# Splitting the 32 expert places of a hierarchical mixture layer into three sizes instead of two

**Profiler page.** The page is one execution under the profiler, slowest core; times in us unless marked ns, Lnnn a source line. Parts: engine busy times, 40 slices in busy tenths (PEclk is TensorE's granted clock), DMA queues, the critical chain, the costliest instruction groups (busy, mean ns, idle before and its releaser), DMA issues. The chain is left out here.

```text
span 2069.8 us, 16761 instructions
## 1 busy us (share of the span) xinstructions
PE 1796.9 (87%) x5928; PEld 899.4 (43%) x5928; DVE 628.8 (30%) x974; ACT 292.3 (14%) x555; POOL 108.4 (5%) x124
## 2 busy tenths in 40 slices
PE   7999999899776889998789999971699999999970
PEld 3444444334365554444355555540344444444420
DVE  1222148944366660000223433327110100000003
ACT  1111100011311550001111121110010111111110
POOL 1000000000000000000000000003111111111100
PEclk9999999999967999999889999985799999999995
DMA  5010001001000302005100000005499999999956
GB/s 193 21 42 0 21 30 41 30 30 41 10 0 0 143 1 82 21 21 217 70 0 11 21 10 10 10 21 244 154 366 426 415 424 418 417 414 412 416 199 244
DMA packets 43491, 292.21 MB, mean 141 GB/s; under 512 B 5419, under 2 KB 5755, under 8 KB 31138
## 3 DMA queue, kind: packets, MB, share of 16 engines
q1 hardware_dynamic: 32322, 257.53, 31.1%
q0 software_dynamic: 9952, 29.62, 3.8%
q10 hardware_dynamic: 1152, 4.19, 0.5%
HBM read 273.91 MB, written 21.60 MB: 143 GB/s over the span
## 5 line engine op out<-in xcount | busy, mean ns | idle before, releaser
L1737 PE MATMUL psum<-arena 128*128 128x512 f32 (+1 forms) x1024 | 338.2, 596 | 1.3 <-DVE arena L1793 1.3
L387 PE MATMUL psum<-arena 128*128 128x512 f32 x704 | 309.3, 602 | 16.3 <-ACT arena L417 13.4
L1214 PE MATMUL psum<-arena 128*128 128x512 f32 x512 | 226.9, 597 | 2.4 <-DVE arena L1294 1.3
L387 PEld LDWEIGHTS psum<-arena 128*128 128x128 f32 x704 | 135.9, 194 | 188.9 <-issue 170.5
L1737 PEld LDWEIGHTS psum<-arena 128*128 128x128 f32 (+1 forms) x1024 | 132.3, 164 | 184.5 <-issue 182.8
L247 PE MATMUL psum<-arena 128*128 128x512 f32 x384 | 169.2, 600 | 3.9 <-DVE arena L283 3.9
L971 PE MATMUL psum<-arena 128*128 128x512 f32 x384 | 165.0, 592 | 1.6 <-DVEq L104 1.6
L459 DVE SCALAR_TENSOR_TENSOR arena<-arena (+1 forms) x117 | 150.2, 1284 | 17.5 <-issue 13.5
L1214 PEld LDWEIGHTS psum<-arena 128*128 128x128 f32 x512 | 96.3, 192 | 112.8 <-issue 107.6
L247 PEld LDWEIGHTS psum<-arena 128*128 128x128 f32 x384 | 72.9, 192 | 95.6 <-issue 91.6
L971 PEld LDWEIGHTS psum<-arena 128*128 128x128 f32 x384 | 72.9, 190 | 93.1 <-issue 93.1
(11 more groups left out here) (235 smaller groups left out, 1522.7 us busy)
## 6 DMA issues: line engine op xcount, KB each, us to landing
arena<-w_gu SPq DMA_DIRECT2D x64, 2048.0 KB, 11.5
arena<-w_down SPq DMA_DIRECT2D x32, 2048.0 KB, 11.6
arena<-w_feat SPq DMA_DIRECT2D x22, 512.0 KB, 3.3
arena<-x SPq DMA_DIRECT2D x16, 512.0 KB, 3.4
arena<-ca_wkv SPq DMA_DIRECT2D x4, 2048.0 KB, 9.5
arena<-yc SPq DMA_DIRECT2D x8, 1024.0 KB, 15.0
arena<-w_out SPq DMA_DIRECT2D x1, 6144.0 KB, 18.8
arena<-w_tok SPq DMA_DIRECT2D x2, 2048.0 KB, 14.8
```

Source lines behind the costliest of these rows:

```text
L387: ins = pe.matmul(e.PS[:, 2 * j + h, :], W[j][:, k, :], HT[:, k, 512 * h:512 * h + 512], start=k == 0, stop=k == KD - 1)
L1214: ins = pe.matmul(out[:, 512 * h:512 * h + 512], src[:, k, :], w[:, k, 512 * h:512 * h + 512], start=k == 0, stop=k == KD - 1)
L1737: ins = pe.matmul(out, XT[p][:, k, 0:tokens_], WGU[p][:, k, c * EH:(c + 1) * EH], start=k == 0, stop=k == KD - 1)
```

**Old kernel.**

- time, median of 3: 2070.87 us (2070.75 to 2071.43)
- the profiled execution's own time: 2071.52 us, span 2069.8 us
- TensorE busy over the span: 1796.9 us (87%)
- VectorE, ScalarE, GpSimd busy: 628.8, 292.3, 108.4 us
- mean granted clock of TensorE: 0.932
- gate/up matmuls (L1737), both kinds of place: 338.2 us, x1024
- down matmuls, large (L1763) and small (L1758): 112.5 us, x256 and 58.4 us, x256
- token and hidden transposes (L1725, L1746): 28.0 us, x192, for the tokens
- loads of w_gu and w_down: 64 and 32 of 2048 KB, median 11.5 and 11.6 us from issue to landing

**Task.**

```python
def hierarchical_moe(h, wg, bg, we, be, w_gate, w_up, w_down):
    ...
    g_prob = jax.nn.softmax((ht @ wg + bg).astype(jnp.float32), axis=-1)
    g_p, g_idx = lax.top_k(g_prob, 1)
    e_logits = (ht @ we + be).astype(jnp.float32).reshape(t, N_EXPERT_GROUPS, EXPERTS_PER_GROUP)
    e_in = e_logits[jnp.arange(t), g_idx[:, 0]]
    e_p, e_loc = lax.top_k(jax.nn.softmax(e_in, axis=-1), TOP_K)
    gates = g_p * e_p / jnp.sum(e_p, axis=-1, keepdims=True)
    expert = g_idx * EXPERTS_PER_GROUP + e_loc
    ...
    def expert_block(args):
        xb, e = args
        hid = jax.nn.silu(xb @ w_gate[e]) * (xb @ w_up[e])
        return hid @ w_down[e]
    ...
    y = jnp.zeros((t, d), h.dtype).at[tok_s].add(yb[dest] * g_s[:, None].astype(h.dtype))
```

**Modification.** Ranks 0 to 7 keep 128 tokens, ranks 8 to 15 now hold 96, ranks 16 to 31 keep 64. A place of 96 is served in two parts that use the same weights one after the other: 64 tokens over two column tiles, then 32 tokens over four column tiles, whose matmuls are 256 columns wide and whose rows are gathered and scattered as quarter rows. All the pipelines (tokens, hidden, down, gather, scatter) now step by part, 40 in all, while the weight buffers step by place and are released after the last part of a place. The order after the pinned places is small, middle, small, large. The table of tokens is loaded in seven pieces instead of three. The columns of the gate/up weights are interleaved by quarters instead of halves, on the host, so that every part finds gate and up beside each other; the overflow loop follows that layout. The weights of each expert are still loaded once.

```diff
@@ -46,7 +46,7 @@
 NFEAT = 3 * XBC_T + 1
 MAX_BLOCKS = SEQ // P
 MAX_OVER = 20
-PINNED, N_BIG, SMALL = 2, 16, P // 2
+PINNED, N_BIG, N_MID, SMALL = 2, 8, 8, P // 2
 TS = SEQ + P
 SKIP = 1 << 20
...
@@ -1572,9 +1572,10 @@
             v.tensor_scalar(X, X, float(NE - 1), None, ALU.min)
             v.drain()
             v.tensor_scalar(N, N, float(P), float(SMALL), ALU.mult, ALU.add)
-            v.tensor_scalar(B, X, N_BIG - 0.5, float(P - SMALL), ALU.is_lt, ALU.mult)
-            v.drain()
-            op(N, N, B, ALU.add)
+            for n in (N_BIG, N_BIG + N_MID):
+                v.tensor_scalar(B, X, n - 0.5, float(P // 4), ALU.is_lt, ALU.mult)
+                v.drain()
+                op(N, N, B, ALU.add)
             v.scalar_tensor_tensor(N, X, float(TS), N, ALU.mult, ALU.add)
             v.drain()
...
     WGU, WD, at = e.W_gu, e.W_d, e.at_exp
     XT = [A(at + D * p, KD, P) for p in (0, 1)]; at += 2 * D
-    E_ = A(at, 2, EH // 2); at += EH
+    E_ = A(at, 4, P); at += EH
     HID = [A(at + EH * p, EH) for p in (0, 1)]; at += 2 * EH
     HT = [A(at + EH * p, EH // P, P) for p in (0, 1)]; at += 2 * EH
     Y = [A(at + D * p, D) for p in (0, 1)]; at += 2 * D
     assert at <= ARENA, at
     at = AT_HT
     XG = [A(at + D * p, D) for p in (0, 1)]; at += 2 * D
-    IX = A(at, NE, 4); at += NE * 4
+    IX = A(at, NE + N_MID, 4); at += (NE + N_MID) * 4
     assert at <= e.at_LG
     IXI = IX.bitcast(I32)
     S = e.sems("exp", "ix_ld ix_ready xg_ld0 xg_ld1 y_st0 y_st1 xT_psum xT_ready gu_half gu_psum g_silu gu_read "
...
@@ -1610,17 +1612,27 @@
     xg_ld, y_st = (S.xg_ld0, S.xg_ld1), (S.y_st0, S.y_st1)
     PX, PY = e.pair(0), e.pair(3)
     PH = e.PS[:, 0, :]
-    PGU = [e.PS[:, 2 + 2 * p:4 + 2 * p, :] for p in (0, 1)]
-    HE = EH // 2
-    halves = lambda ap: ap.rearrange("(t o) n -> (t o) n", o=1)
+    PGU = [e.pair(1 + p) for p in (0, 1)]
+    rows_of = lambda ap, n: ap.rearrange("r (h n) -> (r h) n", h=n) if n > 1 else ap
     line = list(range(PINNED))
-    large, few = list(range(PINNED, N_BIG)), list(range(N_BIG, NE))
-    while large or few:
-        line += ([few.pop(0)] if few else []) + ([large.pop(0)] if large else [])
-    small = [r >= N_BIG for r in line]
-    h3_rows, yc_rows = e.d.h3.rearrange("r (h n) -> (r h) n", h=2), e.d.yc.rearrange("r (h n) -> (r h) n", h=2)
+    large, mid, few = list(range(PINNED, N_BIG)), list(range(N_BIG, N_BIG + N_MID)), list(range(N_BIG + N_MID, NE))
+    while large or mid or few:
+        for kind in (few, mid, few, large):
+            line += [kind.pop(0)] if kind else []
+    Part = namedtuple("Part", "x rank n ix")
+    parts = []
+    for x, r in enumerate(line):
+        parts.append(Part(x, r, 1 if r < N_BIG else 2, r))
+        if N_BIG <= r < N_BIG + N_MID:
+            parts.append(Part(x, r, 4, NE + r - N_BIG))
+    NP = len(parts)
+    last = {q.x: i for i, q in enumerate(parts)}
+    def fourths(i, ps):
+        return ps[:, 0:2 * EH // parts[i].n].rearrange("p (q s n) -> p q s n", s=2, n=P)
     with nc.Block() as block:
         @block.sync
...
@@ -1632,179 +1644,174 @@
                 p = x % 2
                 number[x] = sp.value_load(e.PERM[0:1, line[x]:line[x] + 1], min_val=0, max_val=NE - 1)
                 for h, (ld, free) in enumerate(((wa_ld, S.gu_half), (wb_ld, S.gu_psum))):
-                    sp.wait_ge(free, x - 1)
+                    sp.wait_ge(free, last[x - 2] + 1)
                     sp.dma_start(WGU[p][:, 4 * h:4 * h + 4, :], e.half_gu(ds(number[x], 1), h)).then_inc(ld[p], 16)
             gate_up(PINNED)
             for x in range(PINNED, NE):
                 if x + 1 < NE:
                     gate_up(x + 1)
-                sp.wait_ge(S.y_psum, x - 1)
+                sp.wait_ge(S.y_psum, last[x - 2] + 1)
                 sp.dma_start(WD[x % 2], e.down_w(ds(number[x], 1))).then_inc(wd_ld[x % 2], 16)
         @block.gpsimd
         def _(g):
...
+            def gather(i):
+                p, q = i % 2, parts[i]
+                if i >= 2:
+                    g.wait_ge(S.xT_psum, i - 1)
+                g.indirect_dma_start(out=XG[p][:, 0:D // q.n], out_offset=None, in_=rows_of(e.d.h3, q.n),
+                                     in_offset=bass.IndirectOffsetOnAxis(ap=IXI[:, q.ix, 0:1], axis=0)).then_inc(xg_ld[p], 16)
+            def scatter(i):
+                p, q = i % 2, parts[i]
+                g.wait_ge(S.y_out, i + 1)
+                g.indirect_dma_start(out=rows_of(e.d.yc, q.n), out_offset=bass.IndirectOffsetOnAxis(ap=IXI[:, q.ix, 1:2], axis=0), in_=Y[p][:, 0:D // q.n],
+                                     in_offset=None, bounds_check=2 * SEQ * q.n - 1, oob_is_err=False).then_inc(y_st[p], 16)
             tab = e.d.tab.rearrange("(x r) c -> r x c", r=TS)
             g.dma_start(IXI[:, 0:N_BIG], tab[0:P, 0:N_BIG]).then_inc(S.ix_ld, 16)
...
+            for h in range(2):
+                g.dma_start(IXI[h * SMALL:(h + 1) * SMALL, N_BIG:NE], tab[0:SMALL, N_BIG:NE]).then_inc(S.ix_ld, 16)
+            for h in range(4):
+                g.dma_start(IXI[h * P // 4:(h + 1) * P // 4, NE:], tab[SMALL:SMALL + P // 4, N_BIG:N_BIG + N_MID]).then_inc(S.ix_ld, 16)
+            g.wait_ge(S.ix_ld, 112)
             gather(0)
             gather(1)
...
+            g.wait_ge(S.ix_ready, 2)
+            for i in range(NP):
+                if i + 2 < NP:
+                    gather(i + 2)
+                if i >= 1:
+                    if i >= 2:
+                        g.wait_ge(y_st[i % 2], 16 * (i // 2))
+                    scatter(i - 1)
+            g.wait_ge(y_st[NP % 2], 16 * (NP // 2))
+            scatter(NP - 1)
+            for p in (0, 1):
+                g.wait_ge(y_st[p], 16 * ((NP + 1 - p) // 2))
         @block.scalar
         def _(act):
...
         @block.tensor
         def _(pe):
...
+            def tokens(i):
+                p = i % 2
+                pe.wait_ge(xg_ld[p], 16 * (i // 2) + 16)
+                if i >= 2:
+                    pe.wait_ge(S.hT_ready, i - 1)
+                for k in range(KD // parts[i].n):
                     ins = pe.transpose(PX[:, k * P:(k + 1) * P], XG[p][:, k * P:(k + 1) * P], e.ident)
                 ins.then_inc(S.xT_psum, 1)
...
+            def cut(n, k):
+                t = P // n
+                w = min(512, 1024 // n)
+                return [(slice(c % n * t, c % n * t + t), slice((c // n) * w, (c // n) * w + w), slice(c * w, (c + 1) * w)) for c in range(1024 // w)]
+            def gate_up(i):
+                p, q = i % 2, parts[i]
+                if i >= 2:
+                    pe.wait_ge(S.gu_read, i - 1)
                 for k in range(KD):
                     if k % 4 == 0:
...
+                        pe.wait_ge((wa_ld, wb_ld)[k // 4][q.x % 2], 16 * (q.x // 2) + 16)
+                    for rows, out, cols in cut(q.n, k):
+                        ins = pe.matmul(PGU[p][rows, out], XT[p][:, k, 0:P // q.n], WGU[q.x % 2][:, k, cols], start=k == 0, stop=k == KD - 1)
                     if k == KD // 2 - 1:
                         ins.then_inc(S.gu_half, 1)
                 ins.then_inc(S.gu_psum, 1)
...
+            def hidden(i):
+                p = i % 2
+                pe.wait_ge(S.gu_read, i + 1)
+                for k in range(EH // P // parts[i].n):
                     ins = pe.transpose(PH[:, k * P:(k + 1) * P], HID[p][:, k * P:(k + 1) * P], e.ident)
                 ins.then_inc(S.hT_psum, 1)
...
+            def down(i):
+                p, q = i % 2, parts[i]
+                pe.wait_ge(wd_ld[q.x % 2], 16 * (q.x // 2) + 16)
+                pe.wait_ge(S.hT_ready, i + 1)
+                if i >= 1:
+                    pe.wait_ge(S.y_out, i)
+                for k in range(EH // P):
+                    for rows, out, cols in cut(q.n, k):
+                        ins = pe.matmul(PY[rows, out], HT[p][:, k, 0:P // q.n], WD[q.x % 2][:, k, cols], start=k == 0, stop=k == EH // P - 1)
                 ins.then_inc(S.y_psum, 1)
...
+            def tokens_out(i):
+                p, n = i % 2, parts[i].n
+                v.wait_ge(S.xT_psum, i + 1)
+                if i >= 2:
+                    v.wait_ge(S.gu_psum, i - 1)
+                t, gain = P // n, e.pcol("g_ffn", KD)
+                if n == 1:
+                    v.tensor_tensor(XT[p], PX.rearrange("p (k n) -> p k n", n=P), bc(gain.unsqueeze(2), [P, KD, P]), ALU.mult).then_inc(S.xT_ready, 1)
                 else:
...
+                    out = XT[p].rearrange("p (h j) t -> p j h t", h=n)[:, :, :, 0:t]
+                    v.tensor_tensor(out, PX[:, 0:D // n].rearrange("p (j h t) -> p j h t", h=n, t=t),
+                                    bc(gain.rearrange("p (h j) -> p j h", h=n).unsqueeze(3), [P, KD // n, n, t]), ALU.mult).then_inc(S.xT_ready, 1)
+            v.wait_ge(S.ix_ld, 112)
+            v.tensor_scalar(IXI[:, N_BIG:NE, 0:2], IXI[:, N_BIG:NE, 0:2], 2.0, e.pcol("half", 1), ALU.mult, ALU.add).then_inc(S.ix_ready, 1)
```

(118 more changed lines are left out.)

**Outcome.** The edit cost 2.3% of the run time.

The changed kernel takes 2118.61 us (median of 4, 2117.65 to 2121.24) against 2070.81 us: ratio 1.0233 (95% interval 1.0215 to 1.0251), 47.8 us slower, and outside the range given.

A forecast was written before the change was run, and what follows sets the result against it. TensorE and DMA were both taken as full, with DMA setting the pace after the change. Gains of 10 us at the end and 2 us from gathers, less 4 us start and 1 us bubbles, gave 7 us: 2064 us, range 2048 to 2079.

The forecast's parts named there:

- the condition at the end of the sum: Expert stage: the 7 us gain holds only if no middle rank holds over 96 tokens and wakes the overflow loop; unpriced.
- four column tiles of 32 tokens work side by side: Expert matmuls on TensorE: a part of 32 tokens costs half of a small one, 5.4 us.
- The 2 us set aside for extra transposes and waits: TensorE, per middle place: estimated extra transposes and short waits, leaving a saving of about 3 us a place.
- this saving would not become time: Expert stage: TensorE saves 20 to 30 us in all, but every weight byte is still loaded, so DMA sets the pace.
- The gain at the end of the stage: End of expert stage: DMA full to the end and short places last bring the last output near 1998 us, 10 us sooner.
- 2 us for fewer bytes: Token gathers of the expert stage: narrower gathers save 1 MB, 2 us.
- 4 us for a later start: Before the expert stage: four more table loads at 0.84 us each and longer index arithmetic delay the start about 4 us.
- 1 us for bubbles: Weight queue: buffers of a middle place come free late, costing perhaps 1 us.
- The way named as the strongest to the other side: Expert stage: 32-token part costs as much as a small part, 10.7 us and transposes; 2079 us with later start and bubbles; slower 0.20.

**Why the prediction was wrong.**

The main cause of the outcome is one block of the overflow loop (the serial code behind the expert places, for tokens that fit in none), run for one token. The expert just past the eight large places, rank 8, has 97 tokens, one more than its place holds. The block loads the expert's 6 MB again and runs with nothing beside it: from the last output of the places to the first load of the final phase 74.6 us pass after the change and 26.2 us before, 48.4 us, against 47.8 us of measured loss. With nine large and seven middle places and nothing else changed the block is gone and the kernel takes 2066.5 us, 0.24% under the 2070.6 us of the kernel before. The two-size kernel shows about the same price with no new code in it: thirteen large places, one block, 2102.2 us; fourteen, no block, 2056.8 us.

Point by point:

- The step that failed is the condition at the end of the sum, "if no middle rank holds over 96 tokens". It was named but neither priced nor given a chance or a place in the range. It is not met: rank 8 holds 97 tokens, and the block costs 48.4 us. The trace before already showed this. In the scatter of the overflow block, 128 rows with one token among them made 144 packets, 143 under 512 B: 16 that are no rows and one for each of the 127 rows without a token. The DMA view of the kernel before from the scatter of rank 8's place almost to the next one (1760.67 to 1778.2 us), and the same for ranks 9 (1794.15 to 1811.7) and 13 (1928.03 to 1945.5):

```profile
DMA packets 731, 7.39 MB, mean 421 GB/s; under 512 B 111, under 2 KB 111, under 8 KB 336
q0 software_dynamic: 288, 0.92, 13.0%
...
DMA packets 721, 7.17 MB, mean 409 GB/s; under 512 B 125, under 2 KB 125, under 8 KB 336
...
DMA packets 729, 7.23 MB, mean 414 GB/s; under 512 B 142, under 2 KB 142, under 8 KB 336
```

The scatter and the gather in each stretch make 288 packets, 32 of them no rows; the other 48 of the 336 belong to the weight loads. So 31, 45 and 62 of the 128 rows of the scatter are without a token (111, 125 and 142 less 80), and ranks 8, 9 and 13 hold 97, 83 and 66 tokens. The overflow scatters agree: one row for rank 8 over 96, two for rank 13 over 64 with thirteen large places. A block's cost could be estimated too: 6 MB at 422 GB/s is 15 us, the matmuls of a large place 21 us, and gather and scatter are a DMA trip each on top.

- That four column tiles of 32 tokens work side by side, at half the time of a small part, was right: 64 matmul instructions of 256 columns took 3.66 us, where 32 of 512 columns in two tiles take 7.09 us. The Trainium skill, TensorEngine Tiling (Array Packing), Performance Considerations, gives fourfold column tiling for 32 columns of the stationary operand; by that page the trace agrees. The 2 us set aside for extra transposes and waits were too many for TensorE's own work: a middle place costs 7.09 + 3.65 + 3.66 + 1.93 = 16.3 us of matmuls, a large one 20.9, and it needs 9 transposes where a large one needs 12. TensorE's work shrinks by about 4.6 us a place, not 3.
- That this saving would not become time, since DMA takes over as the limit, was right, and the runs show it: in a full stretch of the changed kernel the DMA share is 1.01 at 425 GB/s while TensorE is busy 77.5 of 80 us. With three quarters of the down matrices not loaded, nine large and seven middle places take 2044.6 us instead of 2066.5, and the kernel before stays at 2071.8 with the same left out. The Trainium skill, HBM Reference, Specifications (TRN2), gives about 358 GB/s a core when both cores of a pair stream and about 425 for one alone; the 412 to 426 GB/s of the full 80 us stretches before and after the change agree with the second.
- The gain at the end of the stage was put at 10 us, with 2 us for fewer bytes, less 4 us for a later start and 1 us for bubbles. That end was over-sized, a second miss: with eight middle places the stage became only 2.5 us shorter. Its last places are a middle one and a small one; TensorE waits 7.5 us there for the middle one's down matrix, with the DMA share at 1.00, and 20 us of its work still follow (1989.34 to 2009.2 us). With nine and seven the stage ends as before, with a large and two small places, and is 7.1 us shorter. The later start was over-sized too: from the first table load to the first gather it is 6.9 us instead of 5.2, and longer index arithmetic does not show (51.4 us instead of 51.7 from the route phase's first GpSimd instruction to the first table load).
- The way named as the strongest to the other side, a costly 32-token part, did not occur: that part took half of a small one's time. The way by which the time did get longer had no number.

What stays open: two sizes with fourteen large places have a stage 7 us shorter than nine and seven with parts, at the same DMA share in the middle. In the first 80 us after 1480 us the parts kernel moves 331 GB/s against 355, 1.9 MB or 4.6 us less, as the first middle place holds its weight buffers through both parts (the gate/up loads that wait for it are issued at 1538 us, 24 us after the pair before them). That this is the reason was argued from the two traces and not tried alone.

**What to carry to other kernels.**

A fixed capacity with a serial fallback is a step function: one row past it costs the whole fallback, here 48 us, more than the 37 us of matmuls that eight tighter places take off TensorE. Before tightening one, count the load of each slot that shrinks (here the small packets of its scatter give it), estimate one fallback from the durations in the trace, and put it into the forecast as a case. And where one engine is busy all the time and the DMA share is 1.00 as well, taking work off that engine buys only the little up to the DMA limit: two sizes with fourteen and with thirteen large places differ by 10 us of matmuls and have the same stage to 0.4 us.

**What the runs showed of the hardware.**

Waits of TensorE cost more than the time that they last, as the matmuls behind them can run at the lower clock. In the changed kernel it idled 7.5 us for a down matrix; the granted clock was 0.92 in the stretch 1980 to 1985 us and 0.50 (1.2 of 2.4 GHz) from 1985 to 1990 us, and the down matmuls of 64 tokens that followed took 6.18 us instead of 3.65:

```profile
1989.34 6.18 PE L1770 MATMUL psum<-arena 128*64 128x512 f32 x16 [7.49 <-DMA arena<-w_down]
```

The same happened at 1742.59 us after gaps of only 1.72 and 0.80 us: 6.67 us for the same matmuls, at a granted clock of 0.54 to 0.61. The overflow block starts at 0.50 after 31.5 us without a matmul, and its gate/up matmuls take 16.44 us, where those of a large place take 13.90. The Trainium skill, TensorE: Matmul & The Clock Gate, What's actually happening, says that the clock has just these two levels, 1.2 and 2.4 GHz, and falls to the lower when the engine was idle; these stretches agree: the lowest granted clock in them is 0.50, and it is 1.00 again from 1749 and from 1995 us.
